# Moving the two copies out of the turned bank within the rounds of a projection prefix

**Trace summary.** The page is one execution under the profiler, slowest core; times in us unless marked ns, Lnnn a source line. Parts: engine busy times, 40 slices in busy tenths (PEclk is TensorE's granted clock), DMA queues, the critical chain, the costliest instruction groups (busy, mean ns, idle before and its releaser), DMA issues.

```text
span 1555.4 us, 26590 instructions; the slowest of 8 cores (1537.5 to 1555.4 us)
## 1 busy us (share of the span) xinstructions
PE 1374.8 (88%) x9462; PEld 830.7 (53%) x9462; DVE 827.9 (53%) x1791; ACT 660.4 (42%) x1336; POOL 103.5 (7%) x146
## 2 busy tenths in 40 slices
PE   1888877999995788888899989999599999899997
PEld 1454444666663555555565656666366654344443
DVE  4545556556545555565536797665365538111117
ACT  4566455457542666667445534444234220000005
POOL 0100000000001211111000000000000000000000
PEclk9879999999996989999999999999799999999999
DMA  9844444344331112122566889989789729353335
GB/s 264 163 90 89 93 95 60 55 68 69 55 53 21 28 29 42 28 31 33 99 122 122 145 157 193 179 171 174 174 164 193 142 61 225 70 88 69 54 54 220
DMA packets 71301, 165.06 MB, mean 106 GB/s; under 512 B 3930, under 2 KB 39130, under 8 KB 65668
## 3 DMA queue, kind: packets, MB, share of 16 engines
q0 software_dynamic: 19152, 81.93, 35.3%
q1 hardware_dynamic: 51648, 81.05, 18.6%
q10 hardware_dynamic: 372, 0.38, 0.1%
HBM read 218.48 MB, written 27.32 MB: 158 GB/s over the span
## 4 chain that ended last, share of the span: by engine, by line
PE 67%; DMA 9%; DVE 9%; ACT 8%; issue 6%; SPq 0%; ACTq 0%; DVEq 0%
PE ps L467 45%; PE ps L1278 12%; DMA ssm_smp<-s_post 3%; DMA s_post<-xs 2%; ACT s_gi L781 2%; DVE s_big L528 2%; DMA s_Sf<-xs 1%; DMA s_post<-sssm 1%; DMA s_big<-xs 1%; PE ps L342 1%; PE ps L672 1%; DVE s_post L1036 1%; PE ps L765 1%; PE ps L686 1%; PE ps L719 1%
## 5 line engine op out<-in xcount | busy, mean ns | idle before, releaser
L467 PE MATMUL ps<-s_big,s_Wp 128*128 128x352 bf16 x4992 | 783.4, 317 | 7.4 <-DVE s_tsb L1138 4.1
L467 PEld LDWEIGHTS ps<-s_big,s_Wp 128*128 128x128 bf16 x4992 | 492.1, 99 | 273.2 <-issue 10.9
L528 DVE SCALAR_TENSOR_TENSOR s_big<-s_big,s_cvec 128x1040 f32<-128x1040 f32 (+1 forms) x132 | 173.2, 1312 | 51.7 <-ACT s_big L502 42.5
L467 PE MATMUL ps<-s_post,s_Wp 128*128 128x512 bf16 x640 | 150.3, 396 | 2.6 <-DVE s_ss L316 2.6
L446 POOL DMA_DIRECT2D s_Wp<-w_cols x124 | 65.9, 533 | 1093.2 <-PE ps L467 1014.2
L976 DVE SCALAR_TENSOR_TENSOR s_post<-s_Sf,s_smp_f,s_post 128x128 f32<-128x128 f32 x256 | 88.9, 347 | 80.9 <-ACT s_post L965 51.0
L1278 PE MATMUL ps<-s_Wp,s_gi 128*128 128x512 bf16 x512 | 112.9, 383 | 7.0 <-DVE s_big L1313 4.9
L1278 PE MATMUL ps<-s_Wp,s_post 128*128 128x512 bf16 x512 | 113.2, 383 | 0.0
L467 PEld LDWEIGHTS ps<-s_post,s_Wp 128*128 128x128 bf16 x640 | 64.2, 102 | 80.3 <-issue 14.3
L494 ACT COPY s_big<-ps 128x352 f32<-128x352 f32 (+1 forms) x88 | 44.3, 515 | 143.4 <-PE ps L467 143.2
L1347 ACT ACTIVATE s_Sb<-s_big 128x2048 bf16<-128x2048 f32 x6 | 11.5, 1911 | 207.2 <-DVE s_big L1313 207.2
(11 more groups left out here) (228 smaller groups left out, 1398.5 us busy)
## 6 DMA issues: line engine op xcount, KB each, us to landing
s_Wp<-w_cols POOLq DMA_DIRECT2D x124, 512.0 KB, 6.4
ssm_smp<-s_post SPq DMA_DIRECT2D x16, 1024.0 KB, 8.5
s_Wp<-w_out POOLq DMA_DIRECT2D x8, 2048.0 KB, 15.8
s_gi<-xs SPq DMA_DIRECT2D x12, 1024.0 KB, 7.7
s_Sf<-scr SPq DMA_DIRECT2D x16, 512.0 KB, 12.3
s_big<-xs SPq DMA_DIRECT2D x6, 1024.0 KB, 23.1
y_own<-s_big SPq DMA_DIRECT2D x6, 1024.0 KB, 3.9
s_Sf<-xs SPq DMA_DIRECT2D x2, 1024.0 KB, 15.1
```

The lines of the kernel that those rows point to most:

```text
L467: ins = e.matmul(bank(bk)[:, 0:c1 - c0], lhsT=Wslot[s][:, kt, :], rhs=src[:, kt, c0:c1], start=(kt == 0), stop=(kt == 15))
L528: e.scalar_tensor_tensor(out=acc[rb][:, lo:hi], in0=raw[rb][:, i + lo:i + hi], scalar=cw(i, ct), in1=acc[rb][:, lo:hi], op0=ALU.mult, op1= ...
```

**Old kernel.**

- time, median of 3 runs: 1563.11 us (1562.43 to 1563.56)
- the profiled execution: 1556.92 us; span of its slowest core 1555.4 us
- spans of the eight cores: 1537.5 to 1555.4 us, mean granted clock 0.944 to 0.952
- TensorE matmuls busy: 1374.8 us, 88% of the span
- VectorE busy: 827.9 us, 53%
- ScalarE busy: 660.4 us, 42%

**Reference program.**

```
hn   = rmsnorm(u, norm_w)
xbc  = hn @ w_in[:, xBC columns]                     # 24 column tiles of 128
xbc_c = silu(causal_dwconv(xbc, conv_w) + conv_b)    # width 4
x, B, C = split(xbc_c)
dt   = softplus(dt_raw + dt_bias);  a = -exp(a_log)
# chunk states: states = einsum('bclgn,bclgr,bclgrp->bcgrpn', B, decay_end, x*dt)
# scan of the chunks, y = (diag + off) + d_skip*x, gate with silu(z), rmsnorm
# ... short convolution group, output projection, residual, final rmsnorm
```

**Change tried.** In ScalarE's list the copy of turned B tile k moves from the head of round k+3 to round k+2, behind the evictions and ahead of the tap of that round. In VectorE's list the weighted copy of turned x tile k moves from the head of round k+3 to round k+2, ahead of that round's taps. TensorE's list, the buffers and all other work are as they were.

```
--- before.py
+++ after.py
@@ -1417,8 +1417,6 @@
                 e.copy(out=sel3[32 * k:32 * k + 32, :], in_=identf[32 * k:32 * k + 32, 32 * k:32 * k + 32])
             e.activation(out=a_bc[:], in_=alog_bc, func=AF.Exp).then_inc(*act_init("a"))
             for j in range(JP, JZ):
-                if 3 <= j <= 6:
-                    btok_act(e, j - 3)
                 if 8 <= j <= JX + 3:
                     first_act(e, j - 4)
                 if j in (29, 31, 33):
@@ -1435,6 +1433,8 @@
                 else:
                     for n in OF_JOB[j]:
                         conv_evict_act(e, j, n)
+                if 2 <= j <= 5:
+                    btok_act(e, j - 2)
                 conv_tap_act(e, j)
                 if j == 3:
                     decay_act(e)
@@ -1506,12 +1506,12 @@
             dt_dve_sum(e, "P")
             dt_dve(e, "P")
             for j in range(JP, JZ):
-                if 7 <= j <= JX + 2:
-                    xdd_dve(e, j - 3)
                 if 3 <= j <= 19 and j % 2:
                     hn_dve_out(e, 8 + (j - 3) // 2)
                 if j == 4:
                     decay_dve(e)
+                if 6 <= j <= JX + 1:
+                    xdd_dve(e, j - 2)
                 if j == 26:
                     dt_dve_sum(e, "O")
                 if j == 27:
```

**After the run.** Run time went down by 0.8%.

The kernel with the change takes 1550.4 us at the median, before 1562.8 us: a ratio of 0.992, 95% interval 0.990 to 0.9939, 12.4 us less. One of its four executions, in which one die had a granted clock of 0.87 to 0.88, took 1645.9 us; such executions are left out of the ratios. On a second chip the ratio was 0.995 (0.9935 to 0.9966), which is 7.8 us of 1559.8; the medians there lie 9.5 us apart.

What follows compares the result with a forecast made beforehand. TensorE was taken as the prefix's busiest engine, halted by late copies, with the stage behind keeping it full. 1563.1 less 16.5 (pairs) and 2.5 (B's copy) gives 1544; predicted 1544.5 us, range 1538 to 1552.

Steps and rivals of the forecast that it cites:

- main step: Prefix, even rounds: TensorE's turn halts six times 4.1 us, 24.4 us, on a weighted copy late only by its place.
- B's copy: ScalarE's copy of turned B: its two halts give perhaps 2.5 of 6.3 us, holding back four taps about 0.9 us each.
- its new place: VectorE, odd tiles: the weighted copy takes 1.22 us while VectorE waits for ScalarE's tap; taps start about where they did.
- next wait in line: Even rounds: input tile's transposes still need VectorE's scaling, which does not move; 1.9 us of each halt stay.
- term of the pair: Prefix: transposes start at 220.5 in place of 223.30, a gain of 2.75 us per pair, six times 16.5 us.

**Why the prediction was right in its main step and too high in its gain.**

I forecast 1544.5 us from 1563.1 (a gain of 16.5 us from the six pairs of rounds 7 to 18 and 2.5 from B's copy); the kernel took 1550.4, inside the range of 1538 to 1552. The main cause of the gain is the earlier weighted copy of the odd x tiles: moved alone, it took six pairs of rounds from 134.7 to 122.7 us in the mean of eight cores, where the whole change took them to 123.2.

- **The halts were rightly read as an order in VectorE's list, and not as its load.** Before, TensorE's turn in each even round waited 4.1 us for a copy that stood behind three taps and a 2.35 us scaling, though its input was there 10 us earlier. After, the line is gone: 24.4 us of waits became 0. With the even tiles' copies alone moved, the line stayed at 24.4 us in six waits and the six pairs at 134.3 us. The turns that wait for those copies never halted, so an earlier copy was worth nothing there.
- **The copy cost nothing at its new place.** Counted from the odd round's turn, the taps of VectorE started at +2.34 us before (211.94 less 209.60) and at +2.33 after (188.24 less 185.91), as forecast: the 1.22 us lie in VectorE's wait for ScalarE's tap.
- **The next wait in line was named rightly.** I expected the transposes of the input tile to wait for the scaling, which would not move. It ended 10.75 us after the odd turn before and 10.76 after; in each of the six pairs they now wait 1.26 us for it. A second wait was put at nothing: the state's matmuls ahead of them halt 0.84 us, until ScalarE has emptied their bank. As the transposes have to wait for the scaling anyway, it moves nothing by itself.
- **The term of the pair was too large: 2.75 us forecast, 1.9 measured (134.7 less 123.2, by six).** It was read off one pair, in which the transposes started 13.70 us after the odd turn. On that core four of the six pairs were like it; in the other two the turn and the state's matmuls ran at full clock (0.61 us each, not 1.01 and 1.06), and the transposes started at 12.92. Now they start at 11.12 in every pair, 0.36 us behind the scaling and not 0.15 as I had it. So they came 2.58 us earlier in four pairs and 1.80 in two, 2.3 in the mean.
- **The other 0.4 us were lost behind the transposes, where I had expected no change.** From their start to the next odd turn TensorE took 9.35 us after; before it was 9.73 in the first pair and then 8.3 and 9.46 in turn, 8.9 in the mean. This goes with the clock: after the halts of 0.84 and 1.26 us the granted clock is 0.50 in the stretch of the transposes, and sixteen of them take 1.87 us; moved one block of the projection later in TensorE's list, away from the halt, they take 1.06 at clock 1.00. Before, the clock fell already at the turn in some pairs (0.55 from there through the transposes, then 1.00 in the projection) and only behind it in others (0.77, then 0.86). The Trainium skill, "TensorE: Matmul & The Clock Gate", section "Wait — 56ns, not 53.3ns?", gives 106.7 ns from one matmul of 128 columns to the next at 1.2 GHz and 55.6 ns at 2.4. An estimate from these two figures is a difference of 0.82 us for sixteen, and the trace agrees with 0.81.
- **What the fall of the clock costs, one core shows.** With the odd tiles' copies alone moved, core 7 had the same two halts, but in its first three pairs the clock stayed at 1.00: 7.80 us from the transposes to the odd turn and a pair of 18.9 or 19.0 us, against 9.47 and 20.6 in its last three. Against 22.4 us before, a pair of 18.9 is a gain of 3.5 us, more than the 2.75 forecast. Why the clock did not fall there, no row says.
- **The step that failed is B's copy: 2.5 us of gain forecast, 2.3 us of loss measured.** I took the 6.3 us that the turn waited for this copy as a cost, and the 2.5 us of them that I counted as gain came from no row. Right behind that turn stood transposes that waited another 1.15 and 0.51 us for the scaling: the chain through the scaling set the pace there already, and a shorter wait ahead of it could give nothing. ScalarE's tap, 0.65 us later in the odd rounds (I had 0.9), then lengthened that very chain, from 10.76 to 11.42 us after the odd turn of round 5, and as much in round 3. With B's copy moved alone, rounds 2 to 7 took 55.5 us against 53.2, and 9.6 us of waits at the transposes stood in place of the 6.3 at the turn. Of the 2.3 us, 1.3 are this chain, on all eight cores; the rest goes with the clock and is missing on two cores. The timing itself (1.0006, 0.9947 to 1.0065) can't show a difference of that size.
- **What held the gain down is shown by taking it away.** With the change and the transposes moved 3.5 us down TensorE's list, the six pairs took 107.0 us and the kernel 0.9755 of before (0.9665 to 0.9845). The same move without the change gave 0.9987 (0.9972 to 1.0001), since the 4.1 us waits for the weighted copy stayed. Before, two chains ended 1.1 us apart in the same round (the scaling at 220.35, the weighted copy at 221.49), and behind the copy the turn and the state's matmuls still stood ahead of the transposes. The change took off the chain over the copy, and its worth ended at the chain over the scaling.

So in the prefix 8.4 us of the forecast 19 came: 11.5 from the pairs, less 2.4 from B's copy and 0.7 on the way into the next stage, where the first projections ran slower in the mean. A second profiled run, on another chip, had 9.4. Of the timed gains, the first (12.4 us) is 3 to 4 us larger than this, which no row explains; that of the second chip (7.8 us by the ratio, 9.5 by the medians) agrees. So it was in part luck that the time fell inside the range: 8.4 us less than 1563.1 would have been 1554.7, outside it.

**What to carry to other kernels.**

When an in-order engine waits for a copy, look at when the copy's input was ready and what stands ahead of it in the other engine's list: a place in a wait of that engine is free. Then read the wait that follows right behind in the same round, since the gain ends there; where it already waits after the first halt (here 0.5 and 1.15 us), shortening the first halt gives nothing, and anything that the move puts into the second chain is a loss. Look at the granted clock behind a halt as well: here it cost about 1.6 us in a pair, more than the halt of 1.26 us ahead of it. And try the two moves together before judging either: the earlier copies alone gave 8 us, the later transposes alone 2, both 34.

**What the runs showed of the hardware that I had not expected.**

- Two halts of 0.84 and 1.26 us with eight matmuls between them were followed by a granted clock of 0.50 over 2.1 us, the level of 1.2 GHz; the sixteen transposes in it took 1.86 or 1.87 us in each of the six pairs of that core. It is no fixed consequence: with the odd tiles' copies alone moved, one core had the same halts three times with a clock of 1.00 behind them (transposes of 1.05 us). And without the change a halt of 4.07 us was followed by the lower clock at once in some pairs only (turn of 1.01 us) and later in others (0.61 us).
- In the kernel with the change and later transposes, cores 0 and 1 were granted 0.81 in every 10 us from 100 to 210 us, at a pair of 19.95 us, while core 2 of the same die had 1.00 and 17.49 us. From 940 to 980 us, and from 1000 to 1040, cores 6 and 7 had 0.81 and cores 4 and 5 of their die 1.00. The stretches of core 0 and then of core 2:

```profile
150.00:200.00 50.00, 50.00 (x288) 25.62 (x287) 34.80 (x35) 31.42 (x41) 2.64 (x5) 0.81 0.58 112
```

```profile
150.00:200.00 50.00, 47.18 (x320) 25.77 (x325) 38.19 (x41) 37.26 (x48) 3.17 (x6) 1.00 0.53 121
```

  The Trainium skill, "TensorE: Matmul & The Clock Gate", section "Seeing it yourself", states a peak-current limit that takes a whole die to 13/16 of the clock (81.2%). The value agrees, and that it is the same limit is argued from the value alone; that it falls on the whole die does not hold here, where it fell on a pair of cores.
